# A bias addition moved from VectorE to TensorE: sixteen one-row matmuls for four additions

## The chip, the core and the metric

The kernel runs on one NeuronCore of a Trainium2 chip. Time is device time in microseconds (us) of one launch. The engines are TensorE (PE; its weight loads are listed apart as PEld), VectorE (DVE), ScalarE (ACT), GpSimd (POOL) and SyncE (SP, which here issues DMAs only).

## The reference

Two layers of a decoder over 256 tokens with 2048 channels, in f32. Each layer is a token mixer with an input and an output projection, and then a retrieval step (PEER): routing picks 16 of 16384 experts per head and token, and rows of two tables are gathered, weighted and summed. The change is in the mixer of layer 1, in its spatial-gating half:

```python
def spatial_gating(u, v, ln_g, ln_b, ws, bs):
    u = jax.nn.gelu(u, approximate=False)
    v = layer_norm(jax.nn.gelu(v, approximate=False), ln_g, ln_b)
    vh = v.reshape(bsz, s // SGU_CHUNK, SGU_CHUNK, SGU_HEADS, SGU_HD)
    wm = jnp.where(mask[None], ws, jnp.zeros((), ws.dtype))
    mixed = jnp.einsum('hts,bnshc->bnthc', wm, vh) + jnp.transpose(bs)[None, None, :, :, None]
    return u * mixed.reshape(bsz, s, D_C)
```

There are 8 heads of 128 channels and 2 chunks of 128 tokens. The bias `bs` has one number for each head and each token of a chunk, the same for all channels of the head and for both chunks.

## The kernel before

**Projections.** A weight matrix comes in parts of 128x1024 (512 KB, `load_part`, L273). ACT rounds each part to fp32r (`w_high`, L729), POOL computes the rest (`w_low`, L379), and PE multiplies in three passes (L476 to L478). There are four buffers for pairs of high and low; PE frees one with each quarter of a bank (`pair_free`), and ACT's next conversion waits for that.

**Layer 1's mixer.** The input projection has sixteen groups: eight for the conformer half (a, g), four for v, four for u. A group for u gives a PSUM bank (banks 0 to 3) with channels on partitions and 256 tokens in a row. Between the groups PE does small pieces for DVE and ACT: group means and variances (L575, L580) behind u's banks 0 and 1, and behind bank 2 the gating matmuls. In these each head and chunk gives 128 channels by 128 tokens of PSUM banks 4 to 7, two heads to a bank:

```python
o = ps[:, 4 + hd // 2, (hd % 2) * SEQ + b * P:(hd % 2) * SEQ + (b + 1) * P]
last = mm(o, vt[:, b, hd * P:(hd + 1) * P], wmT[:, hd, :], start=True, stop=True)   # L590
```

After every second head `gated` goes up by one. PE goes on with u's bank 3, and then waits for `sgu_out` and `y_split` before it starts the output projection, since that writes all eight banks.

**DVE and ACT around it.** DVE scales the conformer half (L1128, L1129) and then goes through the four banks. For each it waits for `gated`, adds the bias in PSUM (L1136), waits until ACT has put gelu(u) into `proj` (`bank_out`, L741, counted by `tile_out`), multiplies (L1139), and raises `sgu_out`. Then it splits the eight results into high and low (L1001). ACT does L741 of u's bank 3 behind the conversions of the next weight group and four silu (L767).

**Order.** Every engine's program is written out by hand; nothing is scheduled. `load_small` (L282) issues layer 1's small loads on SP's queue: subkeys, the gating weights (L294), the bias (L295), and the gain and offset of v's norm. POOL masks the gating weights (L389) when both L294 and L295 have landed.

**After the mixer** come the output projection, a norm, routing, and the gathers that DMA carries, for sixteen heads.

Of the kernel before, what the change touches and what calls it, by code (L numbers as in the profile page):

```python
# [63 lines left out]
def two_layers(nc, x, mix_norm_g, ffn_norm_g, ev_w_in, ev_pool_w, ev_pool_scale, ev_conv_w, ev_w_out,  # L64
# [7 lines left out]
    with ExitStack() as ctx:  # L72
# [22 lines left out]
        uslot = [uring[:, k, :] for k in range(USLOTS)]  # L95
        vslot = [vring[:, k, :] for k in range(VSLOTS)]
        gB = sb("gB", [P, D])
        sgub = gB[:, 0:HEADS * P]
        wmT = gB[:, HEADS * P:2 * HEADS * P].rearrange("p (h t) -> p h t", h=HEADS)
        inv_count, position = gB[:, 0:SEQ], gB[:, SEQ:2 * SEQ]  # L100
        shared = sb("shared", [P, 2 * SECTION])
# [11 lines left out]
        diag = scratch[:, 0:TOPK * P].rearrange("p (j c) -> p j c", c=P)  # L113
        ident = sb("ident", [P, P])
        mean_of = sb("mean_of", [P, P])
        zeros = sb("zeros", [P, P], mybir.dt.bfloat16)
        eps_col = sb("eps_col", [P, 1])
        colA = sb("colA", [P, ROWS_A])
# [108 lines left out]

        SLOTS_FREED_U = USLOTS + BLOCKS * HEADS * TOPK
        SLOTS_FREED_V = VSLOTS + BLOCKS * HEADS * TOPK - len(DVE_ROWS)
        CONSTANTS = 8  # L230
        Q_AT = PARTS - Q_GROUPS * QUARTERS


# [20 lines left out]
        def _(sp):  # L254
# [24 lines left out]
            for L in range(LAYERS):  # L279
                win, wout, wq = by_rows(w_in[L]), by_rows(w_out[L]), by_rows(peer_w_q[L])  # L280

                def load_small():  # L282

                    if L:
                        sp.wait_ge(v_free, L * SLOTS_FREED_V)
                        sp.wait_ge(v_summed, L * len(DVE_ROWS))
                        sp.wait_ge(diag_done, L * BLOCKS * HEADS * TOPK)
                    sp.dma_start(subraw.rearrange("n h (p k) -> n h p k", p=2),
                                 peer_subkeys[L].rearrange("h p n k -> n h p k")).then_inc(keys_in, 16)
                    if L == 0:  # L290
                        sp.dma_start(poolw, ev_pool_w[0].rearrange("g (k p) d -> p (g k) d", p=P))\
                          .then_inc(shared_in, 16)
                    else:
                        sp.dma_start(sguraw, od_sgu_w[0].rearrange("h t s -> t h s")).then_inc(sgu_in, 16)  # L294
                        sp.dma_start(sgub, od_sgu_b[0:1].rearrange("o h t -> o (h t)").to_broadcast([P, HEADS * P]))\  # L295
                          .then_inc(sgu_in, 16)
                        sp.dma_start(vgb[:, 0, :], od_v_norm_g[0:1, :].to_broadcast([P, SECTION]))\
                          .then_inc(shared_in, 16)
                        sp.dma_start(vgb[:, 1, :], od_v_norm_b[0:1, :].to_broadcast([P, SECTION]))\
                          .then_inc(shared_in, 16)  # L300


                GQ = 4 * QUARTERS
                if L == 0:
                    for m in range(GQ):
                        t, q = divmod(m, QUARTERS)
                        load_part(m % RAW, m, win[:, 4 * q:4 * q + 4, t * WCOLS:(t + 1) * WCOLS])
                        if m == RAW - 1:
                            load_small()
                    with sp.Fori(1, 4) as i:  # L310
                        for m in range(GQ):
                            t, q = divmod(m, QUARTERS)
                            load_part(m % RAW, i * GQ + m,
                                      win[:, 4 * q:4 * q + 4, bass.ds(i * SECTION + t * WCOLS, WCOLS)])
                else:
                    order = [(2 + t % 2, t // 2) for t in range(8)]
                    order += [(part, t) for part in (1, 0) for t in range(4)]
                    for m in range(IN_GROUPS * QUARTERS):
                        group, q = divmod(m, QUARTERS)
                        part, t = order[group]  # L320
                        at = part * SECTION + t * WCOLS
                        if m < RAW:
                            row = TOPK - VSLOTS + m * PART // D
                            if row in DVE_ROWS:
                                sp.wait_ge(v_summed, (L - 1) * len(DVE_ROWS) + DVE_ROWS.index(row) + 1)
                            else:
                                after = [j for j in range(row + 1, TOPK) if j not in DVE_ROWS]
                                sp.wait_ge(v_free, L * SLOTS_FREED_V - len(after))
                        load_part(m % RAW, L * PARTS + m, win[:, 4 * q:4 * q + 4, at:at + WCOLS])
                        if m == RAW - 1:  # L330
                            load_small()

                for first, n in ROW_ORDER[L]:
                    with sp.Fori(0, CH // (RAW // 2)) as i:
                        for m in range(RAW):
                            load_part(m, i * RAW + (L * PARTS + IN_GROUPS * QUARTERS + 2 * n + m),
                                      wout[:, bass.ds(i * (RAW // 2) + (first + m // 2), 1),
                                           (m % 2) * PART:(m % 2 + 1) * PART])
                    if n == 0:
                        if L:  # L340
                            sp.wait_ge(sgu_out, CH // 2)
                        else:
                            sp.wait_ge(pooled, len(WINDOWS))
                        sp.dma_start(gB[:, :], ffn_norm_g[L:L + 1, :].to_broadcast([P, D])).then_inc(gain_in, 16)

                for m in range(Q_GROUPS * QUARTERS):
                    t, q = divmod(m, QUARTERS)
                    load_part(m % RAW, L * PARTS + Q_AT + m, wq[:, 4 * q:4 * q + 4, t * WCOLS:(t + 1) * WCOLS])
# [12 lines left out]
        def _(pool):  # L361
            g = nc.gpsimd
            g.memset(ident[:, :], 0.0).then_inc(made, 1)
            g.memset(mean_of[:, :], 1.0 / P).then_inc(made, 1)
            g.memset(zeros[:, :], 0.0).then_inc(made, 1)
            g.memset(eps_col[:, :], EPS).then_inc(made, 1)
            g.memset(subT[:, :, :], 0.0).then_inc(made, 1)
# [92 lines left out]
        def _(pe):  # L460
# [47 lines left out]
            for L in range(LAYERS):  # L508
# [32 lines left out]
                else:  # L541
# [24 lines left out]
                    for t in range(4):  # L566
                        pe.wait_ge(tile_out, bank0 + 12 + t + 1)
                        channel_bank(t, RAW + L * PARTS + (12 + t) * QUARTERS)
                        if t == 0:

                            pe.wait_ge(keys_ready, 4)
                            pe.wait_ge(sgu_copied, 2)
                            pe.wait_ge(conv_summed, CH // 2)
                            for c2 in range(CH // 2):
                                mm(ps[:, 4 + c2, :], mean_of[:, :], proj[:, 2 * c2:2 * c2 + 2, :],  # L575
                                   start=True, stop=True).then_inc(gn_mean, 1)
                        if t == 1:
                            for c2 in range(CH // 2):
                                pe.wait_ge(gn_squared, c2 + 1)
                                mm(ps[:, 4 + c2, :], mean_of[:, :], proj[:, 2 * c2:2 * c2 + 2, :],  # L580
                                   start=True, stop=True).then_inc(gn_var, 1)
                        if t == 2:

                            pe.wait_ge(v_ready, BLOCKS)
                            for hd in range(HEADS):
                                if hd % 2 == 0:
                                    pe.wait_ge(gn_root, hd // 2 + 1)
                                for b in range(BLOCKS):
                                    o = ps[:, 4 + hd // 2, (hd % 2) * SEQ + b * P:(hd % 2) * SEQ + (b + 1) * P]
                                    last = mm(o, vt[:, b, hd * P:(hd + 1) * P], wmT[:, hd, :],  # L590
                                              start=True, stop=True)
                                if hd % 2:
                                    last.then_inc(gated, 1)

# [374 lines left out]
        def _(dve):  # L969
# [3 lines left out]
            def step(ins):  # L973

                steps[0] += 1
                ins.then_inc(dve_step, 1)
                dve.wait_ge(dve_step, steps[0])
# [33 lines left out]
            for L in range(LAYERS):  # L1011
# [49 lines left out]
                else:  # L1061
# [68 lines left out]
                            .then_inc(gn_scaled, 1)  # L1130

                    for c2 in range(CH // 2):
                        mixed = ps[:, 4 + c2, :].rearrange("p (x b t) -> p x b t", x=2, b=BLOCKS)
                        offset = sgub[:, 2 * c2 * P:(2 * c2 + 2) * P].rearrange("p (x t) -> p x t", x=2)
                        dve.wait_ge(gated, c2 + 1)
                        step(v.tensor_tensor(mixed, mixed, offset[:, :, None, :].to_broadcast([P, 2, BLOCKS, P]),  # L1136
                                             ALU.add))
                        dve.wait_ge(tile_out, TB + 12 + c2 + 1)
                        v.tensor_tensor(proj[:, 2 * CH + 2 * c2:2 * CH + 2 * c2 + 2, :],  # L1139
                                        proj[:, 2 * CH + 2 * c2:2 * CH + 2 * c2 + 2, :],  # L1140
# [197 lines left out]
```

## Time and profile before

| | |
|---|---|
| median of 3 runs | 3342.97 us (3340.34 to 3345.83) |
| profiled execution | 3342.97 us, span 3341.2 us |
| PE | 2536.6 us busy, 76% |
| DVE | 1851.9 us busy, 55% |
| POOL | 1559.8 us busy, 47% |
| ACT | 632.4 us busy, 19% |
| mean granted clock of TensorE | 0.881 |
| DMA | 1203.90 MB, mean 360 GB/s |

Busy shares are means over stages that have different limits, so a stage is read on its own: by the engine that is never idle in it, and by the wait that ends last where that engine does stand idle. Times in the views count from the span's start. The matmuls' ends are modelled, so what one costs in a stream is read from start to start. An f32 matmul leaves two records in the trace.

### The profile page before, as it was taken

Reading aid. Unit: us, or ns where it says so; the run is one execution under the profiler, and the core shown is the slowest. Engines: PE = TensorE matmul, PEld = TensorE weight load, DVE = VectorE, ACT = ScalarE, POOL = GpSimd, SP = SyncE. Lnnn points to the kernel's source line nnn. Section 1 sums busy time; section 2 is a strip of 40 time slices with the busy share of each in tenths; the row PEclk is TensorE's granted clock in tenths of the full one; section 3 lists DMA queues with packets and bytes.
Section 4 is the critical chain, followed back from the end, with each engine's and each line's share of the span. In section 5 each row is a group of like instructions: output and inputs, shape, how many; then the busy total and the mean of one; then the engine's idle time right before and its main releaser. Section 6 shows DMA issues by size and latency. Waiting matters only on the chain.

```text
span 3341.2 us, 30027 instructions
## 1 busy us (share of the span) xinstructions
PE 2536.6 (76%) x9051; PEld 1469.4 (44%) x9051; DVE 1851.9 (55%) x2804; ACT 632.4 (19%) x1169; POOL 1559.8 (47%) x1261
## 2 busy tenths in 40 slices
PE   8999676666777777777799995766777777777775
PEld 8988622323333333333399875223333333333332
DVE  6151665555555555555567426655555555555555
ACT  4434210000111000000054542101110010000001
POOL 7876743333334333333378667333333333333332
PEclk9999888888888888888899998888888888888888
DMA  7644699999999999999976447999999999999998
GB/s 236 182 162 160 235 387 421 422 422 422 422 422 422 421 422 422 422 422 422 376 220 183 157 146 287 385 421 422 422 422 422 422 422 421 422 422 422 422 422 331
DMA packets 249612, 1203.90 MB, mean 360 GB/s; under 512 B 24404, under 2 KB 108740, under 8 KB 117828
## 3 DMA queue, kind: packets, MB, share of 16 engines
q0 software_dynamic: 147456, 1073.81, 77.6%
q1 hardware_dynamic: 102084, 129.18, 12.2%
q8 instruction: 39, 0.64, 0.1%
q14 instruction: 33, 0.27, 0.0%
HBM read 1200.81 MB, written 2.10 MB: 360 GB/s over the span
## 4 chain that ended last, share of the span: by engine, by line
DMA 59%; PE 21%; issue 10%; DVE 6%; POOL 3%; ACT 1%; POOLq 0%; DVEq 0%; ACTq 0%; SPq 0%
DMA proj<-in_peer_u,experts 58%; PE ps L476 5%; PE ps L477 5%; PE ps L478 5%; PE ps L678 3%; DVE proj L1249 2%; POOL proj L400 1%; POOL w_low L379 1%; PE ps L470 1%; POOL vring L416 1%; DMA vring<-in_peer_v,experts 1%; DVE proj L1047 1%; DVE proj L1044 0%; PE ps L625 0%; DVE dots L1249 0%
## 5 line engine op out<-in xcount | busy, mean ns | idle before, releaser
L678 PE MATMUL ps<-vring,scratch 128*128 128x512 f32 x3968 | 1790.7, 614 | 727.3 <-ACT scratch L887 704.1
L678 PEld LDWEIGHTS ps<-vring,scratch 128*128 128x128 f32 x3968 | 777.0, 197 | 1741.0 <-issue 1696.2
L1249 DVE CUSTOM_DVE_ANT_0 proj<-proj,ps 128x2048 f32<-128x2048 f32 x448 | 1024.9, 2288 | 893.2 <-DMA proj<-in_peer_u,experts 892.0
L400 POOL DMA_INDIRECT proj<-in_peer_u,experts x512 | 504.6, 985 | 1105.8 <-DVE dots L1249 894.0
L416 POOL DMA_INDIRECT vring<-in_peer_v,experts x512 | 497.5, 972 | 463.9 <-PE ps L678 303.6
L379 POOL TENSOR_TENSOR w_low<-raw,w_high 128x1024 fp32r<-128x1024 f32 x224 | 553.5, 2474 | 186.7 <-ACT w_high L729 185.7
L476 PE MATMUL ps<-zT_high,w_high 128*128 128x256 f32 x1152 | 333.9, 290 | 21.5 <-POOL w_low L379 21.5
L477 PE MATMUL ps<-zT_low,w_high 128*128 128x256 f32 x1152 | 329.8, 286 | 0.0
L478 PE MATMUL ps<-zT_high,w_low 128*128 128x256 f32 x1152 | 329.7, 286 | 0.0
L729 ACT ACTIVATE w_high<-raw 128x1024 fp32r<-128x1024 f32 x224 | 237.8, 1063 | 355.9 <-PE ps L478 355.8
L476 PEld LDWEIGHTS ps<-zT_high,w_high 128*128 128x128 f32 x1152 | 225.0, 195 | 25.0 <-POOL w_low L379 20.5
L1249 DVE CUSTOM_DVE_ANT_0 proj<-proj,xn 128x2048 f32<-128x2048 f32 x64 | 158.9, 2486 | 129.1 <-DMA proj<-in_peer_u,experts 129.0
L477 PEld LDWEIGHTS ps<-zT_low,w_high 128*128 128x128 f32 x1152 | 225.2, 195 | 0.6 <-issue 0.5
L478 PEld LDWEIGHTS ps<-zT_high,w_low 128*128 128x128 f32 x1152 | 225.0, 195 | 0.0
L874 ACT ACTIVATE expo<-below 128x16 f32<-128x16 f32 x32 | 6.9, 216 | 940.7 <-DVE below L1189 940.7
L879 ACT ACTIVATE gelu<-dots 128x16 f32<-128x16 f32 x32 | 6.9, 216 | 843.3 <-DVE dots L1249 843.3
L887 ACT ACTIVATE scratch<-ident,weight 128x128 f32<-128x128 f32 x512 | 153.0, 387 | 15.2 <-DVE weight L1259 15.2
L476 PE MATMUL ps<-w_high,zT_high 128*128 128x512 f32 (+1 forms) x384 | 138.1, 360 | 11.8 <-DVE zT_low L1055 7.0
L477 PE MATMUL ps<-w_low,zT_high 128*128 128x512 f32 (+1 forms) x384 | 137.7, 358 | 0.0
L478 PE MATMUL ps<-w_high,zT_low 128*128 128x512 f32 (+1 forms) x384 | 137.3, 358 | 0.0
L1153 DVE TENSOR_TENSOR h<-ps,h 128x512 f32<-128x512 f32 x16 | 9.8, 682 | 172.9 <-PE ps L478 172.9
L1093 DVE SCALAR_TENSOR_TENSOR ps<-scratch,convT,ps 128x256 f32<-128x256 f32 x224 | 88.1, 483 | 0.0
(157 smaller groups left out, 1281.3 us busy)
## 6 DMA issues: line engine op xcount, KB each, us to landing
raw<-in_ev_w_in SPq DMA_DIRECT2D x64, 512.0 KB, 3.7
raw<-in_od_w_in SPq DMA_DIRECT2D x64, 512.0 KB, 3.7
raw<-in_ev_w_out SPq DMA_DIRECT2D x32, 512.0 KB, 4.1
raw<-in_peer_w_q SPq DMA_DIRECT2D x32, 512.0 KB, 3.5
raw<-in_od_w_out SPq DMA_DIRECT2D x32, 512.0 KB, 3.6
proj<-in_peer_u,experts POOLq DMA_INDIRECT x512, 16.7
vring<-in_peer_v,experts POOLq DMA_INDIRECT x512, 17.9
h<-in_x SPq DMA_DIRECT2D x2, 1024.0 KB, 5.8
```

The source lines that it names most:

```text
L379: g.tensor_tensor(w_low[:, m % PAIRS, :], raw[:, m, :], w_high[:, m % PAIRS, :].bitcast(F32), ALU.subtract).then_inc(low_done, 1)
L400: g.indirect_dma_start(out=uslot[j % USLOTS], out_offset=None, in_=peer_u.rearrange("l e d -> (l e) d"), in_offset=bass.IndirectOffsetOnAx ...
L416: g.indirect_dma_start(out=vslot[j % VSLOTS], out_offset=None, in_=peer_v.rearrange("l e d -> (l e) d"), in_offset=bass.IndirectOffsetOnAx ...
L470: last = mm(ps[:, k // 2, at:at + P], h[:, b, k * P:(k + 1) * P], scale[b], start=True, stop=True)
L476: mm(o, left[0], right[0], start=start, stop=False)
L477: mm(o, left[0], right[1], start=False, stop=False)
L478: return mm(o, left[1], right[0], start=False, stop=stop)
L678: last = mm(ps[:, 4 * b + q, :], diag[:, j, :], vslot[j % VSLOTS][:, q * BANK:(q + 1) * BANK], start=False, stop=False)
L729: a(w_high[:, q, :], raw[:, slot, :], ACT.Copy).then_inc(high_done, 1)
L887: a(diag[:, j, :], ident[:, :], ACT.Copy, scale=weight[:, j:j + 1]).then_inc(diag_done, 1)
L1093: v.scalar_tensor_tensor(sum_, padded[:, c, bass.ds(k * 2 + odd, SEQ)], convT[:, bass.ds(k * 2 * CH + (odd * CH + c), 1)], sum_, ALU.mult, ...
L1249: v.tensor_tensor_reduce(out=slot, in0=slot, in1=tokens, scale=1.0, scalar=0.0, op0=ALU.mult, op1=ALU.add, accum_out=dots[:, j:j + 1]).the ...
```

## The change

The bias is loaded as one row on one partition instead of being spread over 128. A row of ones, 128 long on one partition, is made at the start by one more memset on POOL, and the count of constants that engines wait for goes from 8 to 9. In front of each gating matmul PE now does a matmul of the ones row with the head's 128 biases. It opens the accumulation in PSUM, and the gating matmul adds to it. DVE's four additions, with the wait behind each, are gone.

```diff
-        sgub = gB[:, 0:HEADS * P]
+        sgub = gB[0:1, 0:HEADS * P]
...
+        ones_row = sb("ones_row", [1, P])
...
-        CONSTANTS = 8
+        CONSTANTS = 9
...
-                        sp.dma_start(sgub, od_sgu_b[0:1].rearrange("o h t -> o (h t)").to_broadcast([P, HEADS * P]))\
-                          .then_inc(sgu_in, 16)
+                        sp.dma_start(sgub, od_sgu_b[0:1].rearrange("o h t -> o (h t)")).then_inc(sgu_in, 16)
...
+            g.memset(ones_row[:, :], 1.0).then_inc(made, 1)
...
+                                    mm(o, ones_row[0:1, :], sgub[0:1, hd * P:(hd + 1) * P], start=True, stop=False)
                                     last = mm(o, vt[:, b, hd * P:(hd + 1) * P], wmT[:, hd, :],
-                                              start=True, stop=True)
+                                              start=False, stop=True)
...
-                        mixed = ps[:, 4 + c2, :].rearrange("p (x b t) -> p x b t", x=2, b=BLOCKS)
-                        offset = sgub[:, 2 * c2 * P:(2 * c2 + 2) * P].rearrange("p (x t) -> p x t", x=2)
                         dve.wait_ge(gated, c2 + 1)
-                        step(v.tensor_tensor(mixed, mixed, offset[:, :, None, :].to_broadcast([P, 2, BLOCKS, P]),
-                                             ALU.add))
```

On PE, behind u's bank 2 in layer 1, the program before has the sixteen gating matmuls in a row (`gB` holds the masked weights, `proj` the normed v):

```order
L478 MATMUL ps<-zT_high,w_low 128x256
L590 MATMUL ps<-gB,proj 128x128 [waits gn_root,v_ready]
L590 MATMUL ps<-gB,proj 128x128 x3
L590 MATMUL ps<-gB,proj 128x128 [waits gn_root]
L590 MATMUL ps<-gB,proj 128x128 x3
```

The program of the change has at the same place (lines are one or two higher; `gB` in L591 is the row of biases):

```order
L479 MATMUL ps<-zT_high,w_low 128x256
L591 MATMUL ps<-gB,ones_row 128x128 [waits gn_root,v_ready]
L592 MATMUL ps<-gB,proj 128x128
L591 MATMUL ps<-gB,ones_row 128x128
L592 MATMUL ps<-gB,proj 128x128
L591 MATMUL ps<-gB,ones_row 128x128
L592 MATMUL ps<-gB,proj 128x128
```

The pair stands there sixteen times, and the waits have moved to the first of a pair. On DVE, at the gating, before:

```order
L1129 TENSOR_TENSOR proj<-proj 128x512 [waits dve_step]
L1136 TENSOR_TENSOR ps<-ps,gB 128x512 [waits gated]
L1139 TENSOR_TENSOR proj<-proj,ps 128x512 [waits tile_out,dve_step]
L1136 TENSOR_TENSOR ps<-ps,gB 128x512 [waits gated]
L1139 TENSOR_TENSOR proj<-proj,ps 128x512 [waits tile_out,dve_step]
```

and with the change (L1131 is L1129 before, L1137 is L1139, L1003 is L1001):

```order
L1131 TENSOR_TENSOR proj<-proj 128x512 [waits dve_step]
L1130 RECIPROCAL proj<-proj 128x512 [waits gn_root]
L1131 TENSOR_TENSOR proj<-proj 128x512 [waits dve_step]
L1137 TENSOR_TENSOR proj<-proj,ps 128x512 [waits tile_out,gated] x4
L1003 TENSOR_TENSOR zT_low<-proj,zT_high 128x512 [waits y_rounded] x8
```

The four additions are out, and each multiplication waits for PE's and ACT's counts alone.

## Rows read from the trace of the kernel before

**Rows 1.** The page, chain that ended last: shares by engine, then by line

```profile
DMA 59%; PE 21%; issue 10%; DVE 6%; POOL 3%; ACT 1%; POOLq 0%; DVEq 0%; ACTq 0%; SPq 0%
DMA proj<-in_peer_u,experts 58%; PE ps L476 5%; PE ps L477 5%; PE ps L478 5%; PE ps L678 3%; DVE proj L1249 2%; POOL proj L400 1%; POOL w_low L379 1%; PE ps L470 1%; POOL vring L416 1%; DMA vring<-in_peer_v,experts 1%; DVE proj L1047 1%; DVE proj L1044 0%; PE ps L625 0%; DVE dots L1249 0%
```

**Rows 2.** Stretches (us): busy PE, PEld, DVE, ACT, POOL, granted clock, DMA share, GB/s

```profile
1680.00:1700.00 20.00, 20.00 (x172) 20.00 (x171) 6.90 (x17) 16.68 (x28) 17.98 (x9) 1.00 0.83 273
1700.00:1800.00 100.00, 100.00 (x835) 100.00 (x835) 89.41 (x221) 43.40 (x48) 83.86 (x35) 1.00 0.62 185
...
1881.00:1890.00 9.00, 4.94 (x12) 3.93 (x13) 5.50 (x9) 6.54 (x11) 2.40 (x2) 0.62 0.34 117
1890.00:1960.00 70.00, 70.00 (x311) 57.93 (x310) 0.00 (x0) 27.56 (x26) 60.45 (x26) 1.00 0.58 195
```

**Rows 3.** Waits of PE, 1840 to 1900: us in total, times, longest

```profile
PE ps L476 <- DVE zT_low L1001: 4.8, 1, 4.8
```

**Rows 4.** The chain that ended last, 1864 to 1886: start, us, what

```profile
1865.22 3.57 PE ps L590 x32
...
1877.53 1.06 ACT w_high L729
...
1882.82 0.61 ACT proj L741
...
1885.06 0.76 PE ps L476
```

**Rows 5.** Groups of instructions, 1865 to 1885: busy us, mean ns, idle before

```profile
L590 PE MATMUL ps<-gB,proj 128*128 128x128 f32 x32 | 3.7, 275 | 0.0
L590 PEld LDWEIGHTS ps<-gB,proj 128*128 128x128 f32 x32 | 3.7, 192 | 0.0
...
L1136 DVE TENSOR_TENSOR ps<-ps,gB 128x512 f32<-128x512 f32 x4 | 2.8, 690 | 0.0
```

**Rows 6.** Timeline of DVE at the gating's end: start, us, [idle before <-releaser]

```profile
1879.77 0.69 DVE L1136 TENSOR_TENSOR ps<-ps,gB 128x512 f32<-128x512 f32 x1
1883.52 0.69 DVE L1139 TENSOR_TENSOR proj<-proj,ps 128x512 f32<-128x512 f32 x1 [3.06 <-ACT proj L741]
```

**Rows 7.** Timeline of PE, both ends of the gating matmuls

```profile
1864.94 0.28 PE L478 MATMUL ps<-zT_high,w_low 128*128 128x256 f32 x1
1865.06 3.74 PE L590 MATMUL ps<-gB,proj 128*128 128x128 f32 x32
1868.55 0.36 PE L476 MATMUL ps<-zT_high,w_high 128*128 128x256 f32 x1
1868.76 0.28 PE L477 MATMUL ps<-zT_low,w_high 128*128 128x256 f32 x1
```

**Rows 8.** Timeline of POOL and ACT, weights for u's bank 3 and behind

```profile
1859.37 10.36 POOL L379 TENSOR_TENSOR w_low<-raw,w_high 128x1024 fp32r<-128x1024 f32 x4 [4.23 <-ACT w_high L729]
...
1877.53 1.06 ACT L729 ACTIVATE w_high<-raw 128x1024 fp32r<-128x1024 f32 x1 [1.82 <-PE ps L478]
```

**Rows 9.** Timeline of SP's queue and POOL, start of layer 1

```profile
1678.01 1.11 SPq L295 DMA_DIRECT2D gB<-in_od_sgu_b  x1
1679.48 0.34 SPq L297 DMA_DIRECT2D shared<-in_od_v_norm_g  x1
...
1691.49 1.08 POOL L389 TENSOR_SCALAR_AFFINE_SELECT scratch<-scratch 128x1024 f32<-128x1024 f32 x1
```

**Rows 10.** DMA issues: count, KB each, median us from issue to landing

```profile
gB<-in_od_sgu_b SPq DMA_DIRECT2D x1, 512.0 KB, 5.6
```

**Rows 11.** Timeline of POOL and ACT, start of the program

```profile
0.97 0.20 POOL L364 MEMSET mean_of<- 128x128 f32 x1
...
8.31 1.91 ACT L698 ACTIVATE xn<-h 128x2048 f32<-128x2048 f32 x1 [4.26 <-DMA h<-in_x]
```

**Rows 12.** The chain that ended last, output projection: last slow record, first fast

```profile
1889.24 0.43 PE ps L476
...
1890.03 0.23 PE ps L478
```

## The prediction, made before the change was run

> **What bounds the kernel now.** I read four views in this order. The page's chain of the work that ended last comes first: 59% of the span hangs on DMA, 58% on the gathers of one expert table alone, and 21% on PE [rows 1]. The change touches neither the gathers nor anything beside them, so its own stage is what has to be judged. The change sits in layer 1's mixer, so the second view is the table of stretches there: PE is busy 20.00 of 20.00 us, then 100.00 of 100.00, and after a gap 70.00 of 70.00, at a granted clock of 1.00 [rows 2]. PE bounds that stage. In it the reader looks for the gap: the stretch from 1881 to 1890 has PE busy for 4.94 of 9.00 us. The third view, the waits of PE, says what the gap is: one wait of 4.8 us for DVE's L1001, the split of the gated result [rows 3]. Ahead of L1001 on DVE stands L1139, which multiplies the gate into u, and ahead of that the bias addition that the change removes, L1136. So the question is whether that addition belongs to the chain into the gap, and whether the matmuls put in its place do.
>
> The fourth view, the chain in that window, answers: PE's L590, then the last channel bank, then ACT (L729 at 1877.53, the silu of L767, another L729, a table load, L741 until 1883.43), then DVE's L1139 and L1001, then PE again at 1885.06 [rows 4]. L1136 is not in it; L590 is.
>
> **The change part by part.** The sum is made against the profiled execution, whose time is 3342.97 us around a span of 3341.2 us. It is also the median of the three runs shown.
>
> *The four additions on DVE, removed.* They take 690 ns each, 2.8 us together [rows 5]. The last starts at 1879.77 and is over at 1880.46; then DVE stands idle for 3.06 us, until ACT's L741 hands it the last bank of u [rows 6]. The three other multiplications become up to 2.8 us earlier, but PE waits for the fourth. Saving: 0. What hides it is ACT's chain; only if that ended 3.06 us earlier or more would the additions count, at most 2.8 us.
>
> *The sixteen matmuls on PE, added.* L590 holds sixteen f32 matmuls of 128x128; the trace shows two records for each, 32 in all [rows 5]. The first starts at 1865.06 and the first matmul behind them at 1868.55 [rows 7]: 3.49 us, or 0.109 us a record (275 ns long each, overlapped). The new ones have the same 128 output columns, the same 128 moving columns and f32 on both sides, and differ in one thing: one partition goes in where 128 did. Sixteen of them at the same spacing: 32 x 0.109 = 3.5 us. One row in is no shorter stream of columns, so I take no gain from it; the end below is 0, should such a matmul cost almost nothing.
>
> *The alternation.* Before, sixteen alike stood in a row; now a one-row matmul and a full one take turns, and the built program gives the one-row kind a tile of 32 rows by 128 columns where every other one has 128 by 128. That makes 32 changes of form, sixteen into the small tile and sixteen out of it. The trace has no such change. The nearest rows are the two ends of L590's group, where PE goes from the channel bank's fp32r matmuls with 256 columns to f32 with 128 and back: into it, 1864.94 to 1865.06, the usual 0.12 us; out of it, 1868.55 to 1868.76, 0.21 us, which is 0.09 more than the usual 0.12 [rows 7]. The lower end is 0. The upper end is a PE that finishes one form before it begins the next: each change then shows the part of a record that is now overlapped, 0.275 - 0.109 = 0.166 us, and with the weight load exposed too (192 ns, rows 5) 0.358 us. Times 32 that is 5.3 or 11.5 us. I take the value of the nearest row, 0.09 for each pair: 16 x 0.09 = 1.4 us.
>
> *Does that reach the end?* The matmuls stand between two channel banks, in order, on an engine with no idle time there. The bank behind them frees w_high's buffers, and ACT's conversion at 1877.53 waited 1.82 us for PE, as did the one before it [rows 8]: ACT has slack and moves with PE. PE's next inputs, w_low for the last bank, are made by POOL from 1859.37 to 1869.73 [rows 8], ahead of their use. The table loads and gelu behind are a fixed chain, so all of it arrives at PE later by as much, and the output projection, the norm and the gathers follow. Nothing here runs on a time of its own. So the whole of it counts.
>
> *The DMA.* The bias row was spread over 128 partitions: 512 KB and 5.6 us to landing [rows 10], with 1.47 us on SP's queue from its issue at 1678.01 to the next at 1679.48 [rows 9]. Now it is 4 KB. Queued behind it on SP are two vectors and the weight parts; they may go out up to 1.47 us earlier. PE is busy throughout 1680 to 1800 [rows 2], and POOL's masking, which waits for this load and for the raw weights, begins at 1691.49 with no wait before it [rows 9]. Gain 0; without that cover at most 1.5 us. Whether one 4 KB row lands slower than a spread one is not shown, but there are 13 us for it.
>
> *The memset on POOL, and the count of nine.* One of 128x128 takes 0.20 us; ACT, the first that waits for the count, then waits 4.26 us for x, and the other engines wait for what ACT makes of it [rows 11]. Cost 0; if uncovered, 0.20 us. The 512 bytes per partition that the new row takes move the small tiles behind it; I see no row for that and count nothing.
>
> **Sum.** 3.5 + 1.4 - 0 = +4.9 us: 3342.97 + 4.9 = 3347.9 us, 0.15% more. Within 0.2% (6.7 us) is about what a measurement of this kernel cannot tell from no change, so the forecast is no measurable change, on the slow side.
>
> **Rivals.**
> *A. PE empties at each change of tile: slower.* Place: the 32 changes between L591 and L592. Price: 0.166 us each, or 0.358 with the weights, so 3.5 + 5.3 = 8.8 us (3351.8) up to 3.5 + 11.5 = 15.0 us (3358.0). It decides from about 0.10 us a change on (3.5 + 32 x 0.10 = 6.7). Against it: the trace's own changes of form cost 0 and 0.09. For it: those are changes of type and width in one tile, not of the tile. The Trainium skill (TensorEngine Tiling, section Tiling Modes, Key Properties) states that changing the tiling mode, and not just the tile, drains TensorE; no row here shows such a change, and by that rule the time would be this rival's.
>
> *B. The new matmuls cost nothing that shows.* PE's gap of 4.8 us could take them if the chain into it were ACT's own. Then 3342.97, or 3341.5 with the DMA's 1.5. Against it are ACT's two waits of 1.82 us for PE [rows 8]: it is PE that ACT follows there.
>
> *C. The clock.* Behind the gap the granted clock in 1881 to 1890 is 0.62 [rows 2]: nine records of the output projection take 0.43 us each, and from 1890.03 on 0.23 [rows 12], so 9 x 0.20 = 1.8 us are lost at the lower of the two levels (1.2 against 2.4 GHz). The gap stays as long, so these 1.8 us stay. Should the new group of 64 records, with holes in it, be granted the lower level for half its length, that costs 32 x 0.109 = 3.5 us more: 3347.9 + 3.5 = 3351.4. In the rows the clock fell only behind an idle PE, and here PE has work throughout.
>
> *D. The additions or the load were on the path.* 2.8 + 1.5 less 3.5: faster by 0.8 us, 3342.2. Even with all covers gone no step here gains 6.7 us.
>
> **Chances.** The forecast 0.50 (its own range 3346 to 3350, from 3.5 us without changes to 7 with twice the 0.09 and the scatter of the runs shown, 3340.34 to 3345.83); A 0.27; B with D 0.15; C 0.04; anything faster by over 0.2% 0.04, for what moving code and tiles may do unseen. Slower by over 0.2% (above 3349.7): A and C, 0.31, and a fifth of the forecast's 0.50 by scatter, 0.08: 0.39. Within: 0.40 + 0.15 + a little of A's low end, 0.57. The range leaves out the fast tail and the last of A: 3343 to 3357.
>
> **What the changed profile would show.** L591 and L592 with 32 records each; the stretch from the first of them to the channel bank about 8.4 us instead of 3.49 (7.0 if a change is free, 12 to 18.5 under A), with weight loads and matmuls still overlapped, and holes between records if A. No L1136; three of the multiplications at once when DVE is free, the fourth still waiting for ACT's L741, for longer than 3.06 us. PE's wait for L1001's successor still 4.8 us: if it shrinks, ACT had been the limit and B holds. The waits of 1.82 us on ACT unchanged. The forecast is wrong if the group takes over 10 us, or if the gap shrinks by more than 1 us.

## The result, and the profile after

The changed kernel takes 3360.44 us (median of 6 runs, 3359.69 to 3363.94), the kernel before in the same session 3342.38 us: ratio 1.0054, 95% interval 1.0042 to 1.0067, 18 us slower. The forecast was 3347.9 in a range of 3343 to 3357.

The gating matmuls' group shows at once where it goes. The timeline of PE at its start and its end, after (start, length, line, output<-inputs, rows x columns of the array, moving shape; each row holds both records of a matmul):

```profile
1864.38 0.48 PE L591 MATMUL ps<-gB,ones_row 1*128 1x128 f32 x2
1864.80 0.49 PE L592 MATMUL ps<-gB,proj 128*128 128x128 f32 x2
1865.21 0.48 PE L591 MATMUL ps<-gB,ones_row 1*128 1x128 f32 x2
...
1866.88 0.48 PE L591 MATMUL ps<-gB,ones_row 1*128 1x128 f32 x2
1867.29 0.80 PE L592 MATMUL ps<-gB,proj 128*128 128x128 f32 x2
1868.02 0.79 PE L591 MATMUL ps<-gB,ones_row 1*128 1x128 f32 x2
...
1884.65 0.80 PE L592 MATMUL ps<-gB,proj 128*128 128x128 f32 x2
1885.10 0.56 PE L477 MATMUL ps<-zT_high,w_high 128*128 128x256 f32 x1
```

Two things are to be seen. From start to start a matmul takes 0.415 us at first, both the one-row and the full one, where L590 took 2 x 0.109 = 0.218 [rows 7]. And from 1867.29 on it is 0.72 us. The group lasts 20.72 us (1864.38 to 1885.10) against 3.49.

The second step is the clock. The table of stretches, after, with columns as in [rows 2]:

```profile
1864.00:1868.00 4.00, 4.00 (x20) 2.81 (x19) 3.97 (x3) 3.40 (x4) 4.00 (x2) 0.91 0.52 172
1868.00:1885.00 17.00, 17.00 (x48) 11.83 (x48) 8.49 (x7) 2.89 (x5) 0.91 (x1) 0.50 0.15 52
1885.00:1888.00 3.00, 3.00 (x16) 3.00 (x16) 0.00 (x0) 0.00 (x0) 0.00 (x0) 0.53 0.00 0
```

The granted clock is 0.50, the lower of its two levels, through the rest of the group and into the channel bank behind it. PE counts as busy all the time, 17.00 of 17.00 us; only the weight loads, 11.83 of 17.00, show that there are holes. Before, those loads were overlapped without a break [rows 5].

The rest of the stage moved as a block. The waits of PE in it, after (us in total, times, longest):

```profile
PE ps L477 <- DVE zT_low L1003: 4.8, 1, 4.8
```

The timeline of DVE's multiplications, after:

```profile
1874.60 1.28 DVE L1137 TENSOR_TENSOR proj<-proj,ps 128x512 f32<-128x512 f32 x2
1879.70 0.69 DVE L1137 TENSOR_TENSOR proj<-proj,ps 128x512 f32<-128x512 f32 x1 [3.82 <-PE ps L592]
1901.23 0.69 DVE L1137 TENSOR_TENSOR proj<-proj,ps 128x512 f32<-128x512 f32 x1 [20.85 <-ACT proj L743]
```

The timeline of ACT's weight conversions behind the group, after:

```profile
1889.49 1.06 ACT L731 ACTIVATE w_high<-raw 128x1024 fp32r<-128x1024 f32 x1 [18.58 <-PE ps L479]
1892.37 1.06 ACT L731 ACTIVATE w_high<-raw 128x1024 fp32r<-128x1024 f32 x1 [1.82 <-PE ps L479]
```

The gap is 4.8 us, as before [rows 3]; ACT waits the same 1.82 us [rows 8], after one wait of 18.58 for the late bank. DVE's third multiplication now waits for PE's gating, which costs nothing, and its fourth for ACT, as it did [rows 6].

The account from the group's start to PE's restart in the output projection: before 20.00 us (1865.06 to 1885.06), after 38.40 (1864.38 to 1902.78), 18.40 more. Of that 17.23 is the group, 20.72 - 3.49, and 1.17 the bank behind it, at the lower clock for its first records. This agrees with the difference of the medians, 18.06. The profiled execution, 3363.71 us, has some 3 us more behind PE's restart, most of it in the gathers, which the medians do not show.

### The profile page after: what moved, and what is told of

Its sections match the earlier page's. It is cut to its first block, busy times and chain, and to the rows that moved or that the text cites. A ratio compares the mean times of both kernels' runs of the same rounds, so it can differ in the third digit from the quotient of the medians.

```text
span 3362.0 us, 30088 instructions
## 1 busy us (share of the span) xinstructions
PE 2550.0 (76%) x9083; PEld 1478.4 (44%) x9083; DVE 1849.6 (55%) x2800; ACT 632.3 (19%) x1169; POOL 1560.0 (46%) x1262
## 4 chain that ended last, share of the span: by engine, by line
DMA 56%; PE 24%; issue 9%; DVE 6%; POOL 3%; ACT 1%; POOLq 0%; DVEq 0%; ACTq 0%; SPq 0%
DMA proj<-in_peer_u,experts 55%; PE ps L680 6%; PE ps L477 5%; PE ps L478 5%; PE ps L479 5%; DVE proj L1247 2%; POOL w_low L380 1%; POOL proj L401 1%; PE ps L471 1%; DMA vring<-in_peer_v,experts 1%; POOL vring L417 1%; DVE proj L1049 1%; DVE proj L1046 0%; PE ps L627 0%; PE ps L592 0%
```

## The experiments

Three theories stood to be told apart. T: every change between the small tile and the full one empties PE. D: the gating matmul waits until the sums of its bias matmul are in PSUM. R: a one-row matmul is dear by itself. And beside them: what brought the clock down.

**Full rows in the same pairs.**

```diff
-    mm(o, ones_row[0:1, :], sgub[0:1, hd * P:(hd + 1) * P], start=True, stop=False)
+    mm(o, mean_of[:, :], sgub[:, hd * P:(hd + 1) * P], start=True, stop=False)
...
```

> The same sixteen pairs in the same order, but the bias matmul has all 128 rows: the mean matrix (1/128 everywhere) times the bias spread over 128 partitions, loaded as before the change; its tile is 128x128 like every other. Theory T (each change between the 32-row and the 128-row tile empties PE, and the holes bring the lower clock): no change of tile is left, so the group takes 64 x 0.109 = 7.0 us and the time is 3342.4 + 3.5 = 3346. Theory D (the second matmul of a pair waits until the first one's sums are in PSUM): the pairs are as they were, the group stays near 20 us and the time near 3360. Theory R (a matmul with one row costs more by itself): like T here, 3346.

Measured: 3348.68 against 3343.17 us, ratio 1.0014 (1.0005 to 1.0024). The timeline of PE, full rows:

```profile
1866.25 0.38 PE L592 MATMUL ps<-gB,mean_of 128*128 128x128 f32 x2
1866.47 0.39 PE L593 MATMUL ps<-gB,proj 128*128 128x128 f32 x2
1866.69 0.39 PE L592 MATMUL ps<-gB,mean_of 128*128 128x128 f32 x2
```

0.22 us from start to start, 7.06 us for the group, granted clock 1.00 throughout, and PE's restart 23.57 us behind the group's start, against 20.00 before: 3.57 us more. D falls: the pairs, their order and their accumulation are those of the change. T and R stand.

**All one-row matmuls first, and bank by bank.** Four of 512 columns in place of sixteen of 128.

```diff
+    def bias(hd, n):
+        mm(ps[:, 4 + hd // 2, (hd % 2) * SEQ:(hd % 2 + n) * SEQ], ones_row[0:1, :],
+           sgub[0:1, hd * P:(hd + n) * P].rearrange("p (x t) -> p x t", x=n)[:, :, None, :]
+           .to_broadcast([1, n, BLOCKS, P]), start=True, stop=False)
...
+    for hd in range(0, HEADS, 2):
+        bias(hd, 2)
+    for hd in range(HEADS):
+        gating(hd, hd % 2 == 1)
```

> One-row bias matmuls, four of 512 columns instead of sixteen of 128 (the same columns in sum), all ahead of the sixteen gating matmuls: two changes of tile instead of 32. T: group 7.0 + 2 x 0.2 = 7.4 us with the clock staying up, time 3342.4 + 3.9 = 3346. D: no gating matmul follows its own bias directly, group 7.0 us, 3346. R: if one-row columns cost about twice (0.415 us against 0.218 per 128 columns), 16 x 0.415 + 3.5 = 10.1 us, 3349, and the slow part is the bias matmuls alone.

> The same four 512-column one-row matmuls, each directly ahead of the four gating matmuls of its bank: eight changes of tile. T: 7.0 + 8 x 0.2 = 8.6 us if the clock stays up, time about 3347.5; the holes stand at the eight changes only. D: a hole behind each bias matmul (four), not ahead of it: about 7.8 us, 3346.7. R: as with all of them first, 10.1 us and 3349.

Measured: first 3350.57 us, ratio 1.0018 (1.0008 to 1.0028), group 8.84 us; by bank 3357.24 us, ratio 1.0031 (1.0016 to 1.0047), group 12.74 us. Both are longer than T foretold, 7.4 and 8.6. One of the five executions by bank took 3348.20 us, near T's 3347.5 and 7 us under the other four; it has no trace, so whether the clock stayed up in it is not shown. The timeline of PE, all first:

```profile
1865.35 3.69 PE L589 MATMUL ps<-gB,ones_row 1*128 1x512 f32 x8
1868.97 5.47 PE L595 MATMUL ps<-gB,proj 128*128 128x128 f32 x32
```

and by bank:

```profile
1865.59 1.12 PE L589 MATMUL ps<-gB,ones_row 1*128 1x512 f32 x2
1866.64 1.16 PE L595 MATMUL ps<-gB,proj 128*128 128x128 f32 x8
1867.73 1.12 PE L589 MATMUL ps<-gB,ones_row 1*128 1x512 f32 x2
1868.78 1.89 PE L595 MATMUL ps<-gB,proj 128*128 128x128 f32 x8
1870.59 2.07 PE L589 MATMUL ps<-gB,ones_row 1*128 1x512 f32 x2
```

The timeline of the weight loads (PEld) inside the one-row stream, all first:

```profile
1867.60 0.18 PEld L589 LDWEIGHTS ps<-gB,ones_row 1*128 1x128 f32 x1 [0.24 <-issue]
1868.03 0.18 PEld L589 LDWEIGHTS ps<-gB,ones_row 1*128 1x128 f32 x1 [0.24 <-issue]
```

R falls: in a row, the eight one-row records follow at 0.43 us, as eight with 128 rows do (3.44 us, below); they take 3.62 us, and the 0.18 more are the price of the one change behind them. It is the gating matmuls behind them, full ones, that are slow. By bank, at the upper clock, a one-row pair of records takes 1.05 us and eight full ones 1.09, which is about 0.2 us over 0.86 and 0.87 without a change (0.86 is measured with 128 rows below, 0.87 is 8 x 0.109): T's price. What T had not foretold is the clock. It falls in both, and with all of them first it falls although there are two changes only. Stretches with one-row matmuls and then gating ones, all first:

```profile
1865.00:1868.40 3.40, 3.40 (x11) 1.61 (x10) 3.37 (x3) 2.86 (x3) 3.40 (x2) 1.00 0.48 163
1868.80:1872.20 3.40, 3.40 (x16) 3.23 (x16) 3.37 (x3) 3.06 (x5) 1.07 (x1) 0.53 0.61 219
```

**No bias matmuls.** The bias is left out of the result.

```diff
-    mm(o, ones_row[0:1, :], sgub[0:1, hd * P:(hd + 1) * P], start=True, stop=False)
...
-              start=False, stop=True)
+              start=True, stop=True)
```

> The change without its sixteen one-row matmuls: the bias is left out of the result. What is left of the change is the missing DVE additions, the 4 KB load and the ninth memset. All theories: these are off the path, so 3342.4, the time before, within 0.1%. If the additions or the load were on the path it would be up to 4 us faster, 3338.

Measured: 3344.25 us, ratio 1.0004 (0.9995 to 1.0014). What is left of the change moves nothing that can be told: PE restarts 20.00 us behind the group's start, as before. DVE's last multiplication, without bias matmuls, in the timeline:

```profile
1881.92 0.69 DVE L1136 TENSOR_TENSOR proj<-proj,ps 128x512 f32<-128x512 f32 x1 [5.87 <-ACT proj L742]
```

The idle time has grown from 3.06 [rows 6] to 5.87 us: the additions' 2.8 us went into a wait, whole.

**How many rows make a small tile.** The pairs of the change with 65 rows (tile 128x128), with 33 (tile 64x128), and with 128 of which 127 are zeros in the stationary matrix, the one that is loaded as weights. The diff shows the line for 65 rows; the load and the row of ones grow with it.

```diff
-    mm(o, ones_row[0:1, :], sgub[0:1, hd * P:(hd + 1) * P], start=True, stop=False)
+    mm(o, ones_row[0:65, :], sgub[0:65, hd * P:(hd + 1) * P], start=True, stop=False)
...
```

> The sixteen pairs of the change, with 65 rows in the bias matmul instead of one (65 rows of 1/65, the bias spread over 65 partitions). In the built program its tile is then 128x128. Theory T (the tile's change empties PE): no changes, group 7.0 us at the upper clock, time as with all 128 rows, about 3347. Rival N (it is the number of rows that differs between neighbours, whatever the tile): holes as in the change, 13 us or more, 3356 to 3360. On the clock: if few rows in use bring the lower level, 65 of 128 in half of the matmuls may or may not; if holes do, it stays up.

> The same with 33 rows, for which the built program has a tile of 64x128: again 32 changes of tile, but half the array's rows in the bias matmuls' tile. T: each change costs 0.2 us as with one row, 7.0 + 6.3 = 13.3 us at the upper clock. On the clock: if holes bring the lower level, it falls as in the change and the group takes about 20.7 us, 3360; if few rows in use do, it may stay up, 13.3 us and 3352.

> The sixteen pairs in a full tile: 128 rows go in, but the stationary matrix has ones in row 0 only and zeros in the 127 others (the bias spread over 128 partitions, as before the change). No change of tile: T says 7.0 us and about 3347. On the clock: if it goes by the rows that stream, it stays up as with the mean matrix; if it goes by the data (zeros switch nothing), it falls some 3 us after the first pair, as with one row, and the group and the bank behind lose 4 us or more.

Measured: 65 rows 3348.82 us, ratio 1.0015 (1.0005 to 1.0024), group 7.06 us; zeros 3349.07, ratio 1.0013 (1.0004 to 1.0022), group 7.06; 33 rows 3362.27, ratio 1.0049 (1.0034 to 1.0064), group 20.34. The timeline of PE with 65 rows:

```profile
1861.65 0.39 PE L592 MATMUL ps<-gB,ones_row 65*128 65x128 f32 x2
1861.87 0.39 PE L593 MATMUL ps<-gB,proj 128*128 128x128 f32 x2
```

the timeline of its weight loads:

```profile
1861.53 0.31 PEld L592 LDWEIGHTS ps<-gB,ones_row 65*128 65x128 f32 x2
1861.76 0.30 PEld L593 LDWEIGHTS ps<-gB,proj 128*128 128x128 f32 x2
```

and both with 33:

```profile
1863.43 0.48 PE L592 MATMUL ps<-gB,ones_row 33*128 33x128 f32 x2
1863.85 0.49 PE L593 MATMUL ps<-gB,proj 128*128 128x128 f32 x2
```

```profile
1863.43 0.29 PEld L592 LDWEIGHTS ps<-gB,ones_row 33*128 33x128 f32 x2
1863.85 0.30 PEld L593 LDWEIGHTS ps<-gB,proj 128*128 128x128 f32 x2
```

It is the tile and not the number of rows: neighbours with 65 and 128 rows follow at 0.22 us, with 33 and 128 at 0.42. Rival N falls. The weight loads show part of what a change takes away: with 65 rows each pair of loads begins 0.11 or 0.12 us ahead of its matmul, with 33 rows it begins together with it. What makes up the rest of the 0.2 us, and whether PE is quite empty by then, is not shown, since the ends of matmuls are modelled. The granted clock went to 0.50 with 33 rows and stayed at 1.00 with 65 and with the zeros.

**What brings the lower clock.** A stream of 64 and of 128 rows without changes in it, and changes without a stream. The first diff is against the run with all one-row matmuls first; 128 rows go in likewise.

```diff
-    mm(ps[:, 4 + hd // 2, ...], ones_row[0:1, :], sgub[0:1, ...]
+    mm(ps[:, 4 + hd // 2, ...], ones_row[0:64, :], sgub[0:64, ...]
...
```

> Four 512-column bias matmuls ahead of the sixteen gating matmuls, as in the run with one row, but with 64 rows (all of 1/64): the built program's tile is 64x128, two changes of tile, no holes in between. What brings the lower clock? If it is matmuls that stream on half the array's rows or fewer: the granted clock falls some 3 us after the first of them, as it did with one row, and the gating matmuls take about 5.4 us instead of 3.5. If with one row it was that a single row streams, and with 33 rows the holes of the 32 changes: it stays up here, and group plus holes take 7.4 us.

> The same with 128 rows (all of 1/128): no change of tile. All theories: the granted clock stays at 1.00 through the group, which takes 7.0 us; a fall here would say that it is 512 columns on one stationary matrix, or the order, and not the rows.

The second is against the change, and leaves the bias out of the result.

```diff
-    mm(o, ones_row[0:1, :], sgub[0:1, hd * P:(hd + 1) * P], start=True, stop=False)
+    mm(o[:, 0:8], ones_row[0:1, :], sgub[0:1, hd * P:hd * P + 8], start=True, stop=True)
...
-              start=False, stop=True)
+              start=True, stop=True)
```

> The pairs of the change with a one-row matmul of 8 columns instead of 128, each overwritten by the gating matmul behind it: the bias is left out of the result. All 32 changes of tile stay, and hardly any one-row streaming. If the holes of the changes bring the lower clock, it falls some 3 us after the first pair, as in the change. If one-row streaming does, it stays at 1.00 here. At the upper clock the group is 3.5 + 32 x 0.2 = 9.9 us and little more for the short matmuls; that would be the price of the changes of tile alone, some 6.4 us, and a time about 3350.

Measured: 64 rows first 3346.50 us, ratio 1.0011 (1.0000 to 1.0023), group 7.23 us; 128 rows first 3344.99, ratio 1.0010 (0.9998 to 1.0021), group 6.93, the four bias matmuls in 3.44, or 0.86 each; 8 columns 3359.62, ratio 1.0048 (1.0026 to 1.0071), group 17.39. The timeline of PE with 64 rows first:

```profile
1865.03 3.70 PE L590 MATMUL ps<-gB,ones_row 64*128 64x512 f32 x8
1868.66 3.84 PE L596 MATMUL ps<-gB,proj 128*128 128x128 f32 x32
```

and with one row of 8 columns, the start and the pair at which the clock falls:

```profile
1866.90 0.38 PE L591 MATMUL ps<-gB,ones_row 1*128 1x8 f32 x2
1867.21 0.49 PE L592 MATMUL ps<-gB,proj 128*128 128x128 f32 x2
...
1869.83 0.38 PE L591 MATMUL ps<-gB,ones_row 1*128 1x8 f32 x2
1870.14 0.78 PE L592 MATMUL ps<-gB,proj 128*128 128x128 f32 x2
```

The stretches of that run ahead of the fall and behind it:

```profile
1867.00:1869.80 2.80, 2.80 (x16) 2.26 (x16) 2.77 (x3) 2.71 (x3) 2.80 (x2) 1.00 0.49 187
1870.60:1886.00 15.40, 15.40 (x54) 12.66 (x54) 8.41 (x7) 2.81 (x5) 0.82 (x1) 0.50 0.17 56
```

With 64 rows back to back the granted clock stays at 1.00 through the group. With 32 changes and hardly any one-row stream it falls; with one-row matmuls back to back and two changes it fell as well. So before each fall inside the group PE did one of two things: it alternated tiles, or it took one-row matmuls back to back. The change alternates, with one row in every second matmul. Whether the two are one cause to the chip stays open. The foretold 9.9 us for this group did not come about because the clock fell; no run has many changes at the upper clock throughout, so the changes' own price is read from the rows before the fall.

**A version faster than both.** If PE's gap is ACT's chain, ACT's order sets it. From the kernel before, DVE's additions kept, ACT does the gelu of u's last bank ahead of the last weight conversion and the last four silu:

```diff
-    between={13: group_squares, 15: lambda: group_output(range(CH // 2, CH))}.get(group))
+    between={13: group_squares, 15: last_u}.get(group))
...
+    def last_u():
+        bank_out(3, proj[:, 2 * CH + 6:2 * CH + 8, :], ACT.Gelu, used + 16 * QUARTERS)
+        group_rounded((0, 1))
...
-    group_rounded()
+    group_output(range(CH // 2, CH))
+    group_rounded((2, 3))
```

> The kernel before, with ACT's order at the mixer's end changed and nothing else: gelu of the last bank of u and the first two roundings stand ahead of the last weight conversion and of the last four silu, which come behind. DVE's additions stay. If PE's wait of 4.8 us is ACT's chain (silu, conversion, table load, gelu), it shrinks by what stood ahead of the gelu and was not covered, to about 3.5 us, and DVE's idle time ahead of its last multiplication from 3.06 to some 1.8 us: 1.3 us less, and up to 1.8 us more if PE's clock then does not fall, 3340 to 3342. If DVE's additions or its split set the wait, it stays 4.8 us and 3343.

Measured: 3340.47 against 3344.06 us, ratio 0.9984 (0.9975 to 0.9993). The waits of PE, gelu first:

```profile
PE ps L476 <- DVE zT_low L1006: 2.3, 1, 2.3
```

DVE's last multiplication in the timeline, gelu first:

```profile
1882.32 0.69 DVE L1144 TENSOR_TENSOR proj<-proj,ps 128x512 f32<-128x512 f32 x1 [0.58 <-ACT proj L741]
```

The stretch behind the gap, gelu first:

```profile
1886.00:1890.00 4.00, 4.00 (x19) 3.32 (x18) 1.85 (x4) 4.00 (x9) 0.68 (x1) 1.00 0.36 131
```

The gap shrinks to 2.3 us, more than foretold, since the table load too now lies ahead of PE's last record; DVE still waits, for 0.58 us. The clock stays at 1.00 behind the gap, where before it had fallen [rows 2, 12], so the 1.8 us that rival C counted behind the gap come back too: 2.5 us + 1.8 us = 4.3 us less, against 3.6 us between the medians.

## Why the prediction was wrong, point by point

**Right.** The additions on DVE, the load and the memset were counted at 0, and the run without bias matmuls gives 1.0004. PE's group was put on the path whole, with ACT, DVE and the gap moving behind it: the gap stayed at 4.8 us and the account closes at 18.40. The sixteen matmuls alone were put at 3.5 us: with full tiles they cost 3.57.

**Wrong: "I take the value of the nearest row, 0.09 for each pair: 16 x 0.09 = 1.4 us."** A pair has two changes of 0.415 - 0.218 = 0.197 us, 0.39 for the pair, 32 x 0.197 = 6.3 us for all. The rows taken as the nearest, the two ends of L590, were changes of type and width in one tile. The run with 65 rows shows that such neighbours cost nothing and the one with 33 that the tile is what costs. The prediction had named that difference, and weighed it too lightly. Its own upper formula, 0.275 - 0.109 = 0.166 for what is no longer overlapped, is 0.03 off the measured 0.197; with exposed weight loads, 0.358, it was too much. The Trainium skill's rule (TensorEngine Tiling, Tiling Modes, Key Properties: a change of the tiling mode drains TensorE) agrees with the trace in that every change costs, 0.197 us; the draining by itself the trace does not show.

**Wrong: "In the rows the clock fell only behind an idle PE, and here PE has work throughout."** It fell inside the group, to 0.50, while PE read busy 17.00 of 17.00 us. At the upper clock the group would take 7.0 + 6.3 = 13.3 us; it took 20.72, so 7.4 us are the clock's, and 1.17 more in the bank behind: 8.6 us, nearly half of the loss. The prediction had kept A and C apart, A with 0.27 and C with 0.04, though C's condition, holes between matmuls, is what A makes. 3.5 + 6.3 + 8.6 = 18.4. The changes of tile alone would have given 3342.97 + 13.3 - 3.5 = 3352.8, inside the range; it is the clock that carried the time past it. Had A been priced with C, the range would have had to reach beyond 3358.

The prediction's own sign of being wrong, a group of over 10 us, came up. So A decided, as it was to do from 0.10 us a change on, and the clock added 8.6 us to its 6.3.

## What to carry to other kernels

A bias by a one-row matmul is no free ride on TensorE: between full matmuls it changes the tile twice. Pad the contraction so that the program keeps the full tile (65 rows did, 33 did not), or put all small-tile matmuls together (64 rows kept the upper clock that way, one row did not), and weigh what is left against an engine that waits anyway, as DVE did here. Read PE's weight loads beside its busy share: PE read 17.00 of 17.00 while it ran at a third of its rate (0.72 against 0.22 us a matmul). Compare the loads between matmuls of the same width: a stream of 512 columns breaks them without any change of tile, 1.61 of 3.40 us with all one-row matmuls first. And two rivals of which one sets up the other have to be priced together.

## What was not expected of the hardware

A change between a 32- or 64-row tile and the full tile cost about 0.2 us each way, for f32 with 128 columns. TensorE's granted clock went to its lower level, 0.50, while PE read busy throughout: while tiles alternated, and behind four one-row matmuls of 512 columns back to back. It stayed at the upper level with 64 rows back to back, with 65 and 128 rows in pairs, and with 127 rows of zeros. In a stream the one-row matmul itself is as long as a full one, 0.43 us a record of 512 columns. The Trainium skill (TensorE: Matmul & The Clock Gate, section Why this matters for your kernels) has a single matmul with 32 rows take the time of one with 128. The streams agree, at 0.43 us a record with one row and with 128; where tiles alternate, each change adds its 0.2 us.
